# Three small moves around the routing of a mixture-of-experts layer: a buffer clear, a weight split and a warming product

**Profiler page.** The page is one execution under the profiler, slowest core; times in us unless marked ns, Lnnn a source line. Parts: engine busy times, 40 slices in busy tenths (PEclk is TensorE's granted clock), DMA queues, the critical chain, the costliest instruction groups (busy, mean ns, idle before and its releaser), DMA issues.

```text
span 700.6 us, 9474 instructions
## 1 busy us (share of the span) xinstructions
PE 676.9 (97%) x3498; PEld 545.3 (78%) x3498; DVE 518.6 (74%) x681; ACT 424.7 (61%) x607; POOL 146.0 (21%) x165
## 2 busy tenths in 40 slices
PE   7999999999999999999999899999999999999992
PEld 4899788777776777778888688888888888888871
DVE  5346654665788675567467998999999999888894
ACT  5746644153764443545233578888888888888881
POOL 4202760012001001100002402222222222222225
PEclk9999999999999999999999999999999999999997
DMA  8723331503683000140084799999999999999844
GB/s 297 253 68 149 133 142 61 190 1 137 236 307 118 1 1 1 60 151 1 1 333 153 268 404 406 400 408 386 405 372 378 400 378 398 382 391 384 332 150 166
DMA packets 33155, 161.23 MB, mean 230 GB/s; under 512 B 6221, under 2 KB 6555, under 8 KB 18396
## 3 DMA queue, kind: packets, MB, share of 16 engines
q1 hardware_dynamic: 23680, 140.40, 50.8%
q0 software_dynamic: 5344, 10.27, 5.5%
q10 hardware_dynamic: 4092, 10.07, 4.1%
HBM read 149.59 MB, written 20.03 MB: 242 GB/s over the span
## 4 chain that ended last, share of the span: by engine, by line
PE 85%; DVE 8%; ACT 2%; POOL 1%; issue 1%; DMA 1%; POOLq 0%; SPq 0%; ACTq 0%; DVEq 0%
PE pj L2213 46%; PE scores L2213 20%; PE tr_v L2213 13%; PE tr_a L2221 2%; PE scores L2683 2%; DVE w_lo L1518 2%; PE tr_v L2221 1%; PE tr_a L2712 1%; DMA raw<-in_dense 1%; POOL rs L782 1%; ACT w_hi L989 1%; DVE w_lo L1489 1%; DVE tiny L1752 0%; DVE prob L1763 0%; DVE mixd L1489 0%
## 5 line engine op out<-in xcount | busy, mean ns | idle before, releaser
L1489 DVE TENSOR_TENSOR wl<-moe_raw,wh 128x2048 fp32r<-128x2048 f32 x96 | 215.7, 2286 | 12.1 <-ACT wh L947 12.0
L947 ACT ACTIVATE wh<-moe_raw 128x2048 fp32r<-128x2048 f32 x96 | 182.3, 1920 | 33.3 <-PE scores L2213 12.0
L780 POOL TENSOR_SCALAR rs<-stat 128x1 f32<-128x1 f32 (+4 forms) x31 | 14.2, 458 | 308.7 <-DVE stat L1710 151.2
L2213 PE MATMUL pj<-w_hi,xT_hi 128*128 128x512 f32 (+2 forms) x176 | 64.2, 365 | 2.0 <-ACT w_hi L989 2.0
L841 POOL DMA_INDIRECT acc_rows<-y,idx_sb x14 | 22.3, 1590 | 202.6 <-ACT y L1411 202.6
L2213 PE MATMUL pj<-w_hi,xT_lo 128*128 128x512 f32 (+2 forms) x176 | 62.6, 356 | 0.0
L2213 PE MATMUL pj<-w_lo,xT_hi 128*128 128x512 f32 (+2 forms) x176 | 61.2, 354 | 0.0
L2213 PE MATMUL pj<-wh,xgh 128*128 128x512 f32 x128 | 51.3, 401 | 0.8 <-issue 0.8
L1518 DVE SCALAR_TENSOR_TENSOR w_lo<-raw,pack_a,w_hi 128x512 fp32r<-128x512 f32 (+2 forms) x64 | 43.8, 745 | 10.5 <-ACT w_hi L989 10.5
L2213 PE MATMUL tr_v<-wh,xgh 128*128 128x512 f32 x128 | 51.2, 400 | 0.0
L2213 PE MATMUL scores<-wh,hTh 128*128 128x512 f32 x128 | 49.9, 390 | 0.6 <-DVE hTl L1489 0.6
(11 more groups left out here) (463 smaller groups left out, 1518.5 us busy)
## 6 DMA issues: line engine op xcount, KB each, us to landing
moe_raw<-in_w_exp_gate SPq DMA_DIRECT2D x32, 1024.0 KB, 7.1
moe_raw<-in_w_exp_up SPq DMA_DIRECT2D x32, 1024.0 KB, 7.4
moe_raw<-in_w_exp_down SPq DMA_DIRECT2D x32, 1024.0 KB, 8.5
raw<-in_dense SPq DMA_DIRECT2D x16, 1024.0 KB, 6.4
raw<-in_dense SPq DMA_DIRECT2D x8, 256.0 KB, 7.0
x_rows<-in_x_prompt SPq DMA_DIRECT2D x4, 512.0 KB, 10.6
xw<-in_x_prompt ACTq DMA_DIRECT2D x1, 2048.0 KB, 8.7
h_rows<-h ACTq DMA_DIRECT2D x4, 512.0 KB, 2.6
```

Source lines behind the costliest of these rows:

```text
L780: link(pool.tensor_scalar(rs[rows, n, cs], stat[rows, n, cs], EPS, None, ALU.add))
L947: act.activation(wh[s4][:, :], moe_raw[n % RING][:, :], ACT.Copy).then_inc(hi_done, 1)
L1489: return dve.tensor_tensor(out, a, b, op)
L2213: return pe.matmul(out, lhsT, rhs, start=start, stop=stop, skip_group_check=True)
```

**Starting point.**

| | before |
|---|---|
| median of 3 executions | 702.23 us (702.14 to 703.15) |
| profiled execution, its own time | 702.36 us |
| its span in the trace | 700.6 us |
| mean granted TensorE clock | 0.991 of full speed |
| TensorE matmuls (PE), busy | 676.9 us, 97% |
| VectorE (DVE), busy | 518.6 us, 74% |
| ScalarE (ACT), busy | 424.7 us, 61% |
| GpSimd (POOL), busy | 146.0 us, 21% |

**Reference program.**

```python
def hier_moe(h, w_rg, b_rg, w_re, b_re, w_g, w_u, w_d):
    t = h.reshape(B * L, D)
    g_prob = jax.nn.softmax(t @ w_rg + b_rg)
    g_top = jnp.argmax(g_prob, axis=-1)
    ...
    top_v, top_i = lax.top_k(jax.nn.softmax(e_in, axis=-1), TOP_K)
    ...
    for e in range(N_EXPERTS):
        y = (jax.nn.silu(t @ w_g[e]) * (t @ w_u[e])) @ w_d[e]
        out = out + gate[:, e:e + 1] * y
```

**Change tried.** The clear of `xs` leaves its place behind the first two gathers of GpSimd and goes to the head of the third expert's turn in GpSimd's loop. The low part of the second weight unit, `split_lo(0, 0, -1)`, goes from behind the gate arithmetic of VectorE to a place ahead of it, just behind the copy of the positions. TensorE makes three warming products for four between the first expert's transposes and its gate products.

```diff
@@ -847,10 +847,11 @@
 
             gather(0, idx_sb[:, 0:1])
             gather(1, idx_sb[:, 1:2])
-            pool.memset(xs[:, :], 0.0).then_inc(xg_clear, 1)
-            pool.wait_ge(xg_clear, 2)
             pool.wait_ge(acc_out, 16 * TILES)
             for e in range(E - 2):
+                if e == 2:
+                    pool.memset(xs[:, :], 0.0).then_inc(xg_clear, 1)
+                    pool.wait_ge(xg_clear, 2)
                 pool.wait_ge(xt_done, 2 * e + 2)
                 gather(e % 2, idx_sb[:, e + 2:e + 3])
                 pool.wait_ge(y_done, 2 * e + 2)
@@ -2015,6 +2016,7 @@
             link(tt(r80[3], r80[3], ev, ALU.mult))
             dve.tensor_reduce(r5[3], r80[3], AX.X, ALU.add).then_inc(route_arg, 1)
             link(dve.tensor_copy(posc, pj[PJ[("pos",)][3]][:, 0:96]))
+            split_lo(0, 0, -1)
             pos, cnt = posc[:, 0:80].rearrange("p (t e) -> p t e", e=E), posc[:, 80:96]
             dve.wait_ge(route_exp, 1)
             link(dve.tensor_reduce(r5[4], r20[1], AX.X, ALU.add))
@@ -2030,7 +2032,6 @@
             link(dve.tensor_copy(gpart[:, 1], grest))
             link(tt(grest, grest, gpart[:, 1], ALU.subtract))
             link(dve.tensor_copy(gpart[:, 2], grest))
-            split_lo(0, 0, -1)
 
             def gates_held():
                 for i in range(2):
@@ -2751,7 +2752,7 @@
                     down(e, c, b, s4(j), 6 * e + (3 + j))
 
             x_turn(0, 0, 16)
-            keep_warm(4)
+            keep_warm(3)
             pj_read(pe, ("entries",))
             for part in range(2):
                 pe.wait_ge(xl_done, part + 1)
```

**After the run.** The edit hardly moved the run time (+0.21%).

The change made the kernel a little slower: 704.16 us (median) against 702.99 us for the kernel before in the same comparison, 1.17 us more; the ratio of the two kernels is put at 1.0021, with a 95% interval of 1.0013 to 1.0029. Forecast were 701.6 us and no clear difference. Of the distance between 701.6 and 704.16 us, 0.76 us lie in the kernel before itself, which took 702.23 us in the three executions that the forecast started from and 702.99 in this comparison.

The account below looks back on a forecast made before the run. The prediction took TensorE as the bound from the first expert's gate products on. Earlier products gave 0.67 us, the removed warming product about 0 and the clear 0: 702.23 - 0.67 = 701.56 us, predicted as 701.6, between 700.9 and 702.4 us.

Parts of the forecast that it names:

- What bounds the kernel: From the first expert's gate products on, TensorE is the bound, busy 50.00 us from 470 to 520 us; their start counts.
- The gain: Before the first expert's gate products: with VectorE free earlier, they start at about 399.18 us for 399.85, 0.67 us less.
- Then xgl starts at about 398.40 us: On VectorE, before the first gate products: free before 398.30 us, it starts xgl at about 398.40 us for 399.07.
- The cast: VectorE's last gate-arithmetic cast, 1.65 us for ten elements a partition, should be short with no clear beside it.
- The feared loss: On TensorE: clock drops with one warming product fewer, first expert's 24 gate products up to 7 us longer, 709 us.

**Why the prediction was wrong.**

The main cause of the measured outcome: the low part of the second weight unit, moved in front of the gate arithmetic, starts 0.25 us before GpSimd's gather of the first expert's rows and holds it for the rest of its 2.29 us. The gather takes 3.10 us instead of 1.19; everything that needs its rows starts 1.90 us later.

- **What bounds the kernel was right.** The prediction held that the start of the first expert's gate products sets the end, because TensorE is busy without a gap from there on. From 470 to 520 us TensorE shows 50.00 of 50.00 us before and after, and a first product 1.30 us later ended in last products 1.30 us later.
- **The gain was there.** Forecast were 0.67 us, from `xgl` (the low part of the first expert's rows) no longer waiting for VectorE. From the first transpose to the first gate product it took 2.79 us before (399.85 - 397.06) and 2.19 us after (401.15 - 398.96): 0.60 us less. With the split put back and the other two parts of the change kept, it took 2.12 us, 0.67 us less, and the kernel took 701.42 us against 702.60 (ratio 0.9981, 0.9969 to 0.9992).
- **The step that failed** is "Then xgl starts at about 398.40 us"; it started at 400.36. The step took the high part of the first half of the rows, which ScalarE had at 398.30 us in the kernel before, as given, and with it the arrival of the gathered rows. The sum had no term for the gather, though the split was moved right on top of it: the rows that the forecast was worked out from begin at 395 us, behind the first gather and behind the split's new place. That term is 1.91 us (3.10 - 1.19); with the 0.60 us gained it leaves the 1.30 us that the traces differ by. The measured ratio of 1.0021 (1.0013 to 1.0029) is 0.9 to 2.0 us more and holds that number.
- **The other parts did not do it.** With the split moved alone, the clear and the four warming products as before, the kernel took 704.44 us against 702.60 (ratio 1.0023, 1.0012 to 1.0034), with a gather of 3.09 us.
- **It is the one long operation that the gather meets, and not a busy VectorE.** The same split in four pieces at the same place left the gather at 1.50 us and the kernel at 702.25 us against 702.60 (ratio 0.9990, 0.9978 to 1.0001). A sum over the same 2048 columns, also 2.29 us long but with one operand read and one column written, left the gather at 1.19 us. Whether the second operand or the long write makes the difference was not tried.
- **The cast was read rightly.** The prediction put the 1.65 us of a ten-element cast down to the clear of `xs` beside it. With the clear moved and the split in its old place, the same cast took 0.17 us; with the clear in its old place and the split moved, another of these casts took 1.77 us and ended with the clear.
- **The feared loss did not come where it was looked for.** Slower was given a chance of 0.06, for a clock that falls with one warming product fewer. Behind the three products the granted clock was 1.00 from 397 to 410 us. It did fall to 0.50, its lower level of 1.2 GHz, from about 392.1 to 395.5 us, while TensorE made earlier warming products without a gap. They ended before the gathered rows arrived: the transposes then waited 0.24 us for the transfer, so this cost nothing here.

The trace of the kernel before held the answer, in the experts' steps. There the gathers meet a split of the same size. Timeline of the kernel before: a gather that began 0.14 us before a split's end, then the third expert's step:

```profile
399.01 1.01 POOL L836 DMA_INDIRECT xg<-h_rows,idx_sb  x1 [2.22 <-PE scores L2683]
...
446.00 2.29 DVE L1489 TENSOR_TENSOR wl<-moe_raw,wh 128x2048 fp32r<-128x2048 f32 x1 [0.82 <-ACT wh L947]
446.85 2.36 POOL L836 DMA_INDIRECT xg<-h_rows,idx_sb  x1 [0.30 <-issue]
448.48 0.69 DVE L1489 TENSOR_TENSOR hid<-act_g,tr_v 128x512 f32<-128x512 f32 x1 [0.19 <-PE tr_v L2213]
449.08 2.28 DVE L1489 TENSOR_TENSOR wl<-moe_raw,wh 128x2048 fp32r<-128x2048 f32 x1
```

The same step of the kernel after, where the moved clear stands ahead of the gather:

```profile
447.29 1.52 POOL L853 MEMSET xs<- 128x1024 f32 x1
447.30 2.29 DVE L1490 TENSOR_TENSOR wl<-moe_raw,wh 128x2048 fp32r<-128x2048 f32 x1 [0.82 <-ACT wh L948]
449.58 1.05 POOL L836 DMA_INDIRECT xg<-h_rows,idx_sb  x1 [0.77 <-POOL xs L853]
```

A gather beside a split takes 2.36 us, from 446.85 to 449.21, which is 0.92 us past the end of the split at 448.29. The same gather in the kernel after starts as the split ends and takes 1.05 us; the gather at 399.01 us takes 1.01 us. In the experts' steps nobody waits for the difference; in the routing the whole kernel does. The term could have been estimated from the trace of the kernel before: VectorE goes on behind the copy of the positions at 393.08 us, 0.25 us ahead of the gather at 393.33, and a split put there holds the gather until its end, 2.29 - 0.25 = 2.04 us, against the 1.91 us measured.

The Trainium skill, "SBUF — State Buffer", section "Who interferes with whom", says that a VectorE instruction with two SBUF inputs contends with a GpSimd instruction that reads SBUF, and that one with a single input, outside the two-port modes, does not. The traces agree: the gather, which reads its row list `idx_sb`, took 3.10 us beside the two-operand split and 1.19 us beside the one-operand sum; that the second operand and not the long write is what counts, no run here shows. The same section tells of a probe in which a `tensor_tensor` did not stall a DMA, and infers why; for these gathers the measurement says otherwise, by 1.91 us.

What stays open: which part of the gather's preparation is shut out (the read of the list was not tried apart from the rest); whether it is the split's second operand or its 2048 written columns that shuts it out; and why the clock fell in the traces of both kernels with the whole split in front. The split did not set that off: the granted clock was down from about 392.1 us, before the early split began at 392.99, and with the split moved alone from about 391.5 us, before 392.52.

**What to carry to other kernels.**

Before work of one engine is moved into another's wait, look at what the other engine is doing in that wait: an engine that is idle may stand beside one whose transfer the whole kernel awaits. In this kernel a long operation of VectorE with two operands in SBUF was such a neighbour for an indirect DMA of GpSimd; put behind the gather, or cut into four pieces, it cost the gather 0 or 0.31 us instead of 1.91. A slow instance of the same pair elsewhere in the trace, where it costs nothing, tells the price beforehand.

**What the runs showed of the hardware that was not expected.**

- Between gather and split the hold was seen in one direction only. A split that meets a gather keeps its length: 2.29 us in the routing and in the third expert's step. In that step of the kernel before, the next split begins at 449.08 us, while the delayed gather still runs, right behind VectorE's operation on `hid` (the expert's hidden values); in the kernel after it begins as long behind the first split's end, 0.79 us, beside a gather that was not delayed.
- GpSimd's clear slows beside a split, but less: in the kernel after it ran with a split at 447.3 us and took 1.52 us, against 0.97 us behind the second gather in the kernel before.
- A cast of ten elements a partition lasted 1.65 and 1.77 us, until GpSimd's clear ended, and 0.17 to 0.33 us where no clear came (0.33 us in the kernel after, where it ended with the second gather). It was under way before the clear's own line in the trace begins (395.17 against 395.82 us), and, with the split in its old place, a cast that began beside the second gather with no clear behind it took 0.17 us; this suggests that the clear holds VectorE off ahead of the start shown for it, but it was not tried apart.
